# Rounded copy of the hidden block to ScalarE, its low part to VectorE, in the second feed-forward of a two-layer trunk

## The chip, the cores and the metric

The kernel runs as one program on the 8 cores of one Trainium2 chip. Every core computes 64 of the 512 tokens at the end (and more of them earlier, where keys and values of all tokens are needed); the cores exchange nothing. The metric is the device time of the slowest core, in microseconds (us). In what follows PE is TensorE, ACT is ScalarE, DVE is VectorE, POOL is GpSimd and SP is SyncE, whose queue issues the weight loads.

## What is computed

Two layers in float32: attention with a forgetting term and a SwiGLU feed-forward, then a spatial gating mixer and a second SwiGLU feed-forward, and a last normalisation. The change touches the second feed-forward alone:

```
D_MODEL = 1024
FFN_HIDDEN = 2816

def swiglu_ffn(h, w_in, w_out):
    g, u = jnp.split(h @ w_in, 2, axis=-1)
    return (jax.nn.silu(g) * u) @ w_out

x = x + swiglu_ffn(rms_norm(x, ffn_norm_w[i]), ffn_w_in[i], ffn_w_out[i])
```

## The kernel before, in words

**Products in two parts.** PE multiplies float32r, a rounded form of float32. So each operand is split: a high part, the rounded copy, and a low part, what the rounding left out (value minus high). PE adds the products of the parts.

**Weights as items.** The weights come as 106 items of 1 MB (128 partitions x 2048 values), numbered 0 to 105. SP loads them in order, each when its buffer is free. For each item, ACT writes the high part (`hi(n)`, L592, into one of four slots `wh`), and DVE subtracts for the low part (`lo(n)`, L887, `wl<-raw,wh`). In some stages an item is shared: DVE does the first 1536 columns and POOL the last 512 (`share(n)`, L520). PE uses item n when both have done their part, and `hi(n)` waits until PE has used item n - 4.

**The second feed-forward.** Items 73 to 94 are `in1` (two for each of 11 chunks of the hidden layer), items 95 to 105 are `out1`. Items 77 to 103 are shared between DVE and POOL. The last two items are split in four pieces of 512 columns each: DVE does six of these (L873), POOL two (L572). The order of work on each engine is written out by hand as a loop over j = 0 to 10. In pass j, ACT and DVE work on the weights two chunks ahead, items 77 + 2j and 78 + 2j; these two are called item A and item B of the pass below.

- PE, pass j: item 73 + 2j of the chunk (8 matmuls), `fold_block` for the chunk before (L1554, 8 small matmuls that turn the result into bank 0 or 1, gate beside value), item 74 + 2j (8 matmuls).
- ACT, pass j: `hi` of item A; `silu_own(j-1)` (L842) of the gate half; `copy_block` (L798), which copies the finished product of chunk j out of PSUM and waits for PE to finish that chunk; `hi` of item B.
- DVE, pass j: `lo` of item A; `hidden_own(j-1)` (L1203), which multiplies value half by gate into `a2`, a block of 128x128; `lo` of item B.
- POOL, pass j: `share` of item A; `hidden_parts(j-1)`, the rounded copy of `a2` into `aT2[..., 0, :]` (L555) and the subtraction of it from `a2` into `aT2[..., 1, :]` (L557); `share` of item B.

After the loop ACT and DVE go on with items 99 to 105, the block of chunk 10 is handled beside item 99, and PE multiplies `aT2` by the `out1` items. In the profile `aT2` stands as `aT`, `a2` as `a` and `sg2` as `sg`.

Of the kernel before, what the change touches and what calls it, by code (L numbers as in the profile page):

```python
# [140 lines left out]
def ge(eng, sem, value):  # L141

    if value > 0:
        eng.wait_ge(sem, value)


def build_program(nc):
# [19 lines left out]
    with ctx:  # L167
# [288 lines left out]
        def _(pool):  # L456
# [91 lines left out]
                    .then_inc(gl_done, 1)  # L548


            def hidden_parts(j):
                r = slice(2 * j, 2 * j + 2)
                a = a2[:, j % 2, :].rearrange("p (e t) -> p e t", t=OWN)
                pool.wait_ge(a2_done, j + 1)
                nc.gpsimd.tensor_copy(aT2[:, r, 0, :], a).then_inc(ah2_done, 1)  # L555
                pool.wait_ge(ah2_done, j + 1)
                nc.gpsimd.tensor_tensor(aT2[:, r, 1, :], a, aT2[:, r, 0, :].bitcast(F32), ALU.subtract)\  # L557
                    .then_inc(al2_done, 1)

            for j in range(CHUNKS):  # L560
                share(FIRST["in1"] + 2 * j + 4)
                if j >= 1:
                    hidden_parts(j - 1)
                share(FIRST["in1"] + 2 * j + 5)
            for i in range(CHUNKS):
                share(FIRST["out1"] + i + 4)
                if i == 0:
                    hidden_parts(CHUNKS - 1)

            for n, q in POOL_PIECES:  # L570
                pool.wait_ge(w_hi, SPLIT_AT[n] + piece_order(n).index(q) + 1)
# [4 lines left out]
        def _(act):  # L576
# [216 lines left out]
            def copy_block(c, n, b):  # L793

                act.wait_ge(items_used, n)

                ge(act, folded, c - 1)
                nc.scalar.activation(y[:, b, :], bank[4 + b][:, :], ACT.Copy).then_inc(y_copied, 1)  # L798
# [39 lines left out]
            def silu_own(j):  # L838
                act.wait_ge(folded, 4 + j + 1)

                ge(act, a2_done, j - 1)
                nc.scalar.activation(sg2[:, j % 2, :], bank[j % 2][:, 0:P], ACT.Silu).then_inc(silu2_done, 1)  # L842

            for j in range(CHUNKS):
                n = FIRST["in1"] + 2 * j
                hi(n + 4)
                if j == 0:
                    root(5, 1, cols[:, 1, 0:1], cols[:, 0, 0:1])
                else:
                    silu_own(j - 1)  # L850
                copy_block(4 + j, n + 2, j % 2)
                hi(n + 5)
            for i in range(CHUNKS):
                hi(FIRST["out1"] + i + 4)
                if i == 0:
                    silu_own(CHUNKS - 1)

            nc.scalar.activation(cols[:, 0, 0:1], bias[:, 0:1], ACT.Sqrt)
            residual_out(2, N_ITEMS)
# [4 lines left out]
        def _(dve):  # L864
# [334 lines left out]
            def hidden_own(j):  # L1199
                dve.wait_ge(silu2_done, j + 1)  # L1200

                ge(dve, al2_done, j - 1)
                nc.vector.tensor_tensor(a2[:, j % 2, :], bank[j % 2][:, P:2 * P], sg2[:, j % 2, :], ALU.mult)\  # L1203
                    .then_inc(a2_done, 1)

            for j in range(CHUNKS):
                n = FIRST["in1"] + 2 * j
                lo(n + 4)
                if j == 0:
                    dve.wait_ge(summed, 2)  # L1210
                    scale_of(5, 1, bank[3][:, 0:1], r_col[:, 3:4])
                    nc.vector.tensor_scalar(fold_r[:, 1, :], fold[:, :], r_col[:, 3:4], None, ALU.mult)\
                        .then_inc(fold_done, 1)
                else:
                    hidden_own(j - 1)
                lo(n + 5)
            for i in range(CHUNKS):
                lo(FIRST["out1"] + i + 4)
                if i == 0:
                    hidden_own(CHUNKS - 1)  # L1220


            residual_own(2)
# [509 lines left out]
```

## Time and profile before

| | |
|---|---|
| time, median of 3 runs | 481.12 us (480.52 to 482.41) |
| span of the profiled execution, slowest core (core 2) | 461.0 us |
| spans of the 8 cores | 456.9 to 461.0 us |
| PE busy over the span | 408.8 us (89%) |
| DVE, ACT, POOL busy over the span | 344.3, 308.0, 163.7 us |
| POOL busy from 364 to 408 us, and from 408 to 427 us | 41.6 of 44 us, 18.8 of 19 us |
| second feed-forward from item 77's `hi` (355.8 us) to the last low piece on DVE | ends at 451.1 us |

The span goes from the first to the last instruction of a core. For the profiled execution no time but its span is at hand; the median of the runs is 20.1 us above that span, which is what lies around the instructions of the core, and a change of the span is added to the median. All rows below are of core 2. A row of a timeline has the start in us from the span's start, the duration, the engine, the line, the operation with what it writes and reads, and in brackets how long the engine stood idle before it and what ended that. Where identical instructions follow each other, they are merged (x2) and the duration runs from the start of the first to the end of the last. An instruction's duration includes the time in which it stands blocked after it has begun. Consecutive instructions of one engine overlap by some 0.1 us in the records.

### The profile page before, as it was taken

How to read it: one execution, taken by the hardware profiler on the slowest of the kernel's cores; microseconds unless marked ns; L12 is line 12 of the kernel's file. 1: busy time of each engine (PE TensorE's matmuls, PEld its weight loads, DVE VectorE, ACT ScalarE, POOL GpSimd, SP SyncE). 2: the span in 40 equal slices, each digit the busy share in tenths (PEclk: the TensorE clock that was granted, in tenths of full speed). 3: DMA queues.
4: the chain of work that ended last, by engine and by line, in shares of the span. 5: the costliest groups of instructions: out<-in, count | busy, mean ns of one | idle time of the engine just before them, and what ended most of it. 6: DMA issues, size and time to landing. Idle time of an engine off the chain costs nothing.

```text
span 461.0 us, 5095 instructions; the slowest of 8 cores (456.9 to 461.0 us)
## 1 busy us (share of the span) xinstructions
PE 408.8 (89%) x1890; PEld 327.6 (71%) x1890; DVE 344.3 (75%) x325; ACT 308.0 (67%) x334; POOL 163.7 (36%) x106
## 2 busy tenths in 40 slices
PE   5995999999999999999999998599497796969684
PEld 4774778888888877888888876477375675858463
DVE  2559537756676488999988879998487885768795
ACT  4565526767746879877776689496296694858561
POOL 2047000220100000000000023686860399999990
PEclk9997999999999999999999999899798897989997
DMA  7999625921300899999999999999499999889300
GB/s 173 275 319 336 218 106 204 314 92 56 127 1 0 300 318 347 344 347 342 344 343 324 329 341 327 356 338 323 180 285 328 362 316 326 302 287 324 116 0 23
DMA packets 19516, 116.34 MB, mean 252 GB/s; under 512 B 2578, under 2 KB 2979, under 8 KB 6436
## 3 DMA queue, kind: packets, MB, share of 16 engines
q1 hardware_dynamic: 18752, 114.89, 73.6%
q10 hardware_dynamic: 740, 1.12, 0.8%
q8 instruction: 15, 0.25, 0.2%
q14 instruction: 9, 0.07, 0.1%
HBM read 115.75 MB, written 0.26 MB: 252 GB/s over the span
## 4 chain that ended last, share of the span: by engine, by line
PE 55%; POOL 20%; DVE 12%; ACT 5%; DMA 3%; issue 2%; SPq 2%; ACTq 0%; DVEq 0%; POOLq 0%
PE bank L1255 13%; PE bank L1257 13%; PE bank L1256 13%; POOL wl L520 7%; DVE wl L887 4%; DMA raw<-w_v 3%; POOL aT L557 3%; PE bank L1389 3%; ACT wh L592 3%; POOL aT L555 3%; POOL sq L472 2%; PE bank L1410 2%; DVE wl L873 2%; PE bank L1411 2%; PE bank L1382 2%
## 5 line engine op out<-in xcount | busy, mean ns | idle before, releaser
L887 DVE TENSOR_TENSOR wl<-raw,wh 128x2048 fp32r<-128x2048 f32 (+1 forms) x76 | 177.1, 2347 | 40.7 <-ACT wh L592 40.4
L592 ACT ACTIVATE wh<-raw 128x2048 fp32r<-128x2048 f32 x76 | 144.4, 1915 | 42.1 <-PE bank L1257 16.0
L520 POOL TENSOR_TENSOR wl<-raw,wh 128x512 fp32r<-128x512 f32 x26 | 47.8, 1856 | 25.7 <-ACT wh L592 25.7
L1257 PE MATMUL bank<-wh,hT 128*128 128x512 f32 x136 | 53.4, 392 | 0.0
L1256 PE MATMUL bank<-wh,hT 128*128 128x512 f32 x136 | 53.2, 391 | 0.0
L1547 PE MATMUL bank<-wh,hT 128*128 128x512 f32 x120 | 51.7, 431 | 0.0
L1546 PE MATMUL bank<-wl,hT 128*128 128x512 f32 x84 | 37.8, 450 | 11.5 <-POOL wl L520 7.4
L499 POOL CAST hT<-hT 128x1024 fp32r<-128x1024 f32 x1 | 3.0, 3032 | 114.9 <-DVE hT L1079 114.9
L1255 PE MATMUL bank<-wl,hT 128*128 128x512 f32 x92 | 37.0, 402 | 1.8 <-DVE wl L887 1.8
L1546 PEld LDWEIGHTS bank<-wl,hT 128*128 128x128 f32 x84 | 17.6, 210 | 19.0 <-POOL wl L520 9.2
L1257 PEld LDWEIGHTS bank<-wh,hT 128*128 128x128 f32 x136 | 25.5, 188 | 5.8
L1256 PEld LDWEIGHTS bank<-wh,hT 128*128 128x128 f32 x136 | 25.6, 188 | 5.1
L1547 PEld LDWEIGHTS bank<-wh,hT 128*128 128x128 f32 x120 | 25.4, 211 | 5.1
L493 POOL CAST k_hc<-k_hl 64x512 fp32r<-64x512 f32 x8 | 9.1, 1138 | 54.7 <-ACT k_hl L667 54.7
L1255 PE MATMUL bank<-xl,wh 128*128 128x512 f32 x64 | 26.4, 412 | 0.0
L1256 PE MATMUL bank<-xh,wh 128*128 128x512 f32 x64 | 25.2, 394 | 0.0
L1255 PEld LDWEIGHTS bank<-wl,hT 128*128 128x128 f32 x92 | 17.3, 188 | 6.3 <-DVE wl L887 2.4
L1255 PE MATMUL bank<-wl,xh 128*128 128x512 f32 x48 | 20.2, 420 | 0.9 <-DVE wl L873 0.9
L887 DVE TENSOR_TENSOR wl_spare<-raw_spare,wh 128x2048 fp32r<-128x2048 f32 (+1 forms) x7 | 17.4, 2482 | 4.4 <-ACT wh L592 4.4
L1554 PEld LDWEIGHTS bank<-fold_r,y 128*128 128x128 f32 x120 | 16.9, 205 | 4.9 <-issue 3.4
L472 POOL TENSOR_TENSOR sq<-sq 128x2048 f32<-128x2048 f32 (+2 forms) x3 | 11.0, 3679 | 25.7 <-ACT sq L614 25.6
L1256 PE MATMUL bank<-wh,xh 128*128 128x512 f32 x48 | 19.9, 414 | 0.0
(250 smaller groups left out, 959.8 us busy)
## 6 DMA issues: line engine op xcount, KB each, us to landing
raw<-w_in SPq DMA_DIRECT2D x30, 1024.0 KB, 10.4
raw<-w_out SPq DMA_DIRECT2D x15, 1024.0 KB, 12.2
raw<-w_so SPq DMA_DIRECT2D x8, 1024.0 KB, 13.1
raw<-w_sv SPq DMA_DIRECT2D x5, 1024.0 KB, 15.6
raw<-w_su SPq DMA_DIRECT2D x5, 1024.0 KB, 18.8
raw<-w_q SPq DMA_DIRECT2D x4, 1024.0 KB, 24.6
raw<-w_ao SPq DMA_DIRECT2D x4, 1024.0 KB, 5.3
raw_hidden<-w_in SPq DMA_DIRECT2D x4, 1024.0 KB, 7.8
```

The costliest lines, as they stand in the source:

```text
L472: nc.gpsimd.tensor_tensor(sq[:, 0:half, :], sq[:, 0:half, :], sq[:, half:2 * half, :], ALU.add)\
L520: nc.gpsimd.tensor_tensor(piece(lo_of(n), 3), piece(raw_of(n), 3), piece(hi_of(n), 3).bitcast(F32), ALU.subtract).then_inc(w_lo_pool, 1)
L555: nc.gpsimd.tensor_copy(aT2[:, r, 0, :], a).then_inc(ah2_done, 1)
L557: nc.gpsimd.tensor_tensor(aT2[:, r, 1, :], a, aT2[:, r, 0, :].bitcast(F32), ALU.subtract)\
L592: nc.scalar.activation(hi_of(n), raw_of(n), ACT.Copy).then_inc(w_hi, 1)
L887: nc.vector.tensor_tensor(lo_of(n)[:, c], raw_of(n)[:, c], hi_of(n)[:, c].bitcast(F32), ALU.subtract)\
L1255: nc.tensor.matmul(out_, a[0], b[1], start=start, stop=False)
L1256: nc.tensor.matmul(out_, a[0], b[0], start=False, stop=False)
L1257: return nc.tensor.matmul(out_, a[1], b[0], start=False, stop=stop)
L1546: nc.tensor.matmul(out_, lhs(kk), piece(lo_of(n), k), start=kk == 0, stop=False)
L1547: ins = nc.tensor.matmul(out_, lhs(kk), piece(hi_of(n), k), start=False, stop=kk == KD - 1)
L1554: ins = nc.tensor.matmul(octo(bank[b])[:, i, :], y[:, b, i * P:(i + 1) * P], fold_r[:, r, :], start=True, stop=True)
```

## The change

`hidden_parts` is taken out of POOL's list. Its rounded copy becomes `hidden_own_high` on ACT, an activation with Copy that waits for `a2` of the same block, in pass j between `copy_block` and `hi` of item B. Its subtraction becomes `hidden_own_low` on DVE, in pass j after `lo` of item B. For the last block both stand after item 99. The wait of `hidden_own` for the low part of two blocks before falls away, as DVE now does both in order. What is computed stays the same.

```
--- before
+++ after
@@ POOL @@
-            def hidden_parts(j):
-                r = slice(2 * j, 2 * j + 2)
-                a = a2[:, j % 2, :].rearrange("p (e t) -> p e t", t=OWN)
-                pool.wait_ge(a2_done, j + 1)
-                nc.gpsimd.tensor_copy(aT2[:, r, 0, :], a).then_inc(ah2_done, 1)
-                pool.wait_ge(ah2_done, j + 1)
-                nc.gpsimd.tensor_tensor(aT2[:, r, 1, :], a, aT2[:, r, 0, :].bitcast(F32), ALU.subtract)\
-                    .then_inc(al2_done, 1)
-
             for j in range(CHUNKS):
                 share(FIRST["in1"] + 2 * j + 4)
-                if j >= 1:
-                    hidden_parts(j - 1)
                 share(FIRST["in1"] + 2 * j + 5)
             for i in range(CHUNKS):
                 share(FIRST["out1"] + i + 4)
-                if i == 0:
-                    hidden_parts(CHUNKS - 1)
@@ ACT @@
+            def hidden_own_high(j):
+                act.wait_ge(a2_done, j + 1)
+                nc.scalar.activation(aT2[:, 2 * j:2 * j + 2, 0, :], a2[:, j % 2, :].rearrange("p (e t) -> p e t", t=OWN),
+                                     ACT.Copy).then_inc(ah2_done, 1)
+
             for j in range(CHUNKS):
...
                     silu_own(j - 1)
                 copy_block(4 + j, n + 2, j % 2)
+                if j >= 1:
+                    hidden_own_high(j - 1)
                 hi(n + 5)
             for i in range(CHUNKS):
                 hi(FIRST["out1"] + i + 4)
                 if i == 0:
                     silu_own(CHUNKS - 1)
+                    hidden_own_high(CHUNKS - 1)
@@ DVE @@
             def hidden_own(j):
                 dve.wait_ge(silu2_done, j + 1)
 
-                ge(dve, al2_done, j - 1)
                 nc.vector.tensor_tensor(a2[:, j % 2, :], bank[j % 2][:, P:2 * P], sg2[:, j % 2, :], ALU.mult)\
                     .then_inc(a2_done, 1)
+
+            def hidden_own_low(j):
+                dve.wait_ge(ah2_done, j + 1)
+                nc.vector.tensor_tensor(aT2[:, 2 * j:2 * j + 2, 1, :], a2[:, j % 2, :].rearrange("p (e t) -> p e t", t=OWN),
+                                        aT2[:, 2 * j:2 * j + 2, 0, :].bitcast(F32), ALU.subtract).then_inc(al2_done, 1)
...
                 else:
                     hidden_own(j - 1)
                 lo(n + 5)
+                if j >= 1:
+                    hidden_own_low(j - 1)
             for i in range(CHUNKS):
                 lo(FIRST["out1"] + i + 4)
                 if i == 0:
                     hidden_own(CHUNKS - 1)
+                    hidden_own_low(CHUNKS - 1)
```

How the instructions stand in a row on ACT, before, from `hi` of item A of pass 1 to `hi` of item B of pass 2 (`wh_51` are the four slots of high parts, `raw_49` the loaded weights, `y_111` the copy of PE's product, `sg2_115` the gate half):

```order
L592 ACTIVATE wh_51<-raw_49 128x2048 [waits w_loaded_4,items_used]
L842 ACT_TABLE_LOAD
L842 ACTIVATE sg2_115<-bank0 128x128 [waits folded]
L798 ACTIVATE y_111<-bank5 128x512 [waits folded,items_used]
L592 ACTIVATE wh_51<-raw_49 128x2048 [waits w_loaded_5,items_used]
L592 ACTIVATE wh_51<-raw_49 128x2048 [waits w_loaded_6,items_used]
L842 ACTIVATE sg2_115<-bank1 128x128 [waits folded]
L798 ACTIVATE y_111<-bank4 128x512 [waits folded,items_used]
L592 ACTIVATE wh_51<-raw_49 128x2048 [waits w_loaded_7,items_used]
```

and the same stretch on ACT after the change:

```order
L579 ACTIVATE wh_51<-raw_49 128x2048 [waits w_loaded_4,items_used]
L829 ACT_TABLE_LOAD
L829 ACTIVATE sg2_115<-bank0 128x128 [waits folded]
L785 ACTIVATE y_111<-bank5 128x512 [waits folded,items_used]
L833 ACTIVATE aT2_95<-a2_116 128x2x64 [waits a2_done]
L579 ACTIVATE wh_51<-raw_49 128x2048 [waits w_loaded_5,items_used]
L579 ACTIVATE wh_51<-raw_49 128x2048 [waits w_loaded_6,items_used]
L829 ACTIVATE sg2_115<-bank1 128x128 [waits folded]
L785 ACTIVATE y_111<-bank4 128x512 [waits folded,items_used]
L833 ACTIVATE aT2_95<-a2_116 128x2x64 [waits a2_done]
L579 ACTIVATE wh_51<-raw_49 128x2048 [waits w_loaded_7,items_used]
```

One instruction that waits for `a2` now stands ahead of every `hi` of an item B, and with it ahead of all that ACT does after.

On DVE, before, from `lo` of the two items before the first block to the items of pass 2:

```order
L887 TENSOR_TENSOR wl_50<-raw_49,wh_51 128x1536 [waits w_hi] x2
L1203 TENSOR_TENSOR a2_116<-bank0,sg2_115 128x128 [waits silu2_done]
L887 TENSOR_TENSOR wl_50<-raw_49,wh_51 128x1536 [waits w_hi] x2
L1203 TENSOR_TENSOR a2_116<-bank1,sg2_115 128x128 [waits silu2_done]
L887 TENSOR_TENSOR wl_50<-raw_49,wh_51 128x1536 [waits w_hi] x2
```

and the same on DVE after the change:

```order
L882 TENSOR_TENSOR wl_50<-raw_49,wh_51 128x1536 [waits w_hi] x2
L1197 TENSOR_TENSOR a2_116<-bank0,sg2_115 128x128 [waits silu2_done]
L882 TENSOR_TENSOR wl_50<-raw_49,wh_51 128x1536 [waits w_hi]
L1202 TENSOR_TENSOR aT2_95<-a2_116,aT2_95 128x2x64 [waits ah2_done]
L882 TENSOR_TENSOR wl_50<-raw_49,wh_51 128x1536 [waits w_hi]
L1197 TENSOR_TENSOR a2_116<-bank1,sg2_115 128x128 [waits silu2_done]
L882 TENSOR_TENSOR wl_50<-raw_49,wh_51 128x1536 [waits w_hi]
```

The subtraction of the block stands between `lo` of item B and `lo` of the next item A; the product `a2` keeps its place behind `lo` of item A.

On POOL, before, over passes 0 to 3:

```order
L520 TENSOR_TENSOR wl_50<-raw_49,wh_51 128x512 [waits w_hi] x3
L555 CAST aT2_95<-a2_116 128x2x64 [waits a2_done]
L557 TENSOR_TENSOR aT2_95<-a2_116,aT2_95 128x2x64 [waits ah2_done]
L520 TENSOR_TENSOR wl_50<-raw_49,wh_51 128x512 [waits w_hi] x2
L555 CAST aT2_95<-a2_116 128x2x64 [waits a2_done]
L557 TENSOR_TENSOR aT2_95<-a2_116,aT2_95 128x2x64 [waits ah2_done]
L520 TENSOR_TENSOR wl_50<-raw_49,wh_51 128x512 [waits w_hi] x2
```

and on POOL after the change, where only the shares are left:

```order
L520 TENSOR_TENSOR wl_50<-raw_49,wh_51 128x512 [waits w_hi] x8
L520 TENSOR_TENSOR wl_hidden0_134<-raw_hidden0_125,wh_51 128x512 [waits w_hi]
L520 TENSOR_TENSOR wl_hidden1_135<-raw_hidden1_126,wh_51 128x512 [waits w_hi]
L520 TENSOR_TENSOR wl_50<-raw_49,wh_51 128x512 [waits w_hi]
L520 TENSOR_TENSOR wl_spare_136<-raw_spare_127,wh_51 128x512 [waits w_hi]
```

The shares follow each other with nothing between them.

## Rows read from the trace of the kernel before

**Rows 1.** The page: busy time of each engine, and the chain by engine.

```profile
PE 408.8 (89%) x1890; PEld 327.6 (71%) x1890; DVE 344.3 (75%) x325; ACT 308.0 (67%) x334; POOL 163.7 (36%) x106
PE 55%; POOL 20%; DVE 12%; ACT 5%; DMA 3%; issue 2%; SPq 2%; ACTq 0%; DVEq 0%; POOLq 0%
```

**Rows 2.** The chain in order of time, merged: start, us, engine, what.

```profile
365.95 5.64 POOL wl L520 x2
371.91 1.86 POOL aT L557
...
434.20 2.77 POOL wl_spare L520
```

**Rows 3.** Groups by line and form, 364 to 452 us: busy, mean ns, idle before.

```profile
L887 DVE TENSOR_TENSOR wl<-raw,wh 128x1536 fp32r<-128x1536 f32 x21 | 45.0, 2158 | 13.2 <-ACT wh L592 13.1
L520 POOL TENSOR_TENSOR wl<-raw,wh 128x512 fp32r<-128x512 f32 x21 | 41.2, 1976 | 6.5 <-ACT wh L592 6.5
L592 ACT ACTIVATE wh<-raw 128x2048 fp32r<-128x2048 f32 x21 | 39.7, 1915 | 6.9 <-PE bank L1411 5.1 <-PE bank L1547 1.8
...
L557 POOL TENSOR_TENSOR aT<-a,aT 128x128 fp32r<-128x128 f32 x11 | 16.4, 1494 | 0.9
...
L555 POOL CAST aT<-a 128x128 fp32r<-128x128 f32 x11 | 12.3, 1121 | 0.0
...
L798 ACT ACTIVATE y<-bank 128x512 f32<-128x512 f32 x11 | 6.6, 600 | 12.2 <-PE bank L1547 12.2
```

**Rows 4.** Timeline of ACT in pass 0 and pass 1.

```profile
363.98 3.71 ACT L592 ACTIVATE wh<-raw 128x2048 fp32r<-128x2048 f32 x2
...
369.00 0.28 ACT L842 ACTIVATE sg<-bank 128x128 f32<-128x128 f32 x1
369.17 0.59 ACT L798 ACTIVATE y<-bank 128x512 f32<-128x512 f32 x1
369.65 1.92 ACT L592 ACTIVATE wh<-raw 128x2048 fp32r<-128x2048 f32 x1
```

**Rows 5.** Timeline of DVE over the same time.

```profile
365.91 1.76 DVE L887 TENSOR_TENSOR wl<-raw,wh 128x1536 fp32r<-128x1536 f32 x1 [1.25 <-ACT wh L592]
...
367.72 2.72 DVE L887 TENSOR_TENSOR wl<-raw,wh 128x1536 fp32r<-128x1536 f32 x1
370.36 0.28 DVE L1203 TENSOR_TENSOR a<-bank,sg 128x128 f32<-128x128 f32 x1
```

**Rows 6.** Timeline of DVE, then of POOL, 425 to 431 us.

```profile
425.12 1.81 DVE L887 TENSOR_TENSOR wl<-raw,wh 128x1536 fp32r<-128x1536 f32 x1
426.86 2.81 DVE L887 TENSOR_TENSOR wl_spare<-raw_spare,wh 128x1536 fp32r<-128x1536 f32 x1
...
425.28 2.77 POOL L520 TENSOR_TENSOR wl<-raw,wh 128x512 fp32r<-128x512 f32 x1
428.02 2.79 POOL L520 TENSOR_TENSOR wl_hidden<-raw_hidden,wh 128x512 fp32r<-128x512 f32 x1
```

**Rows 7.** Timelines in the mixer, 300 us: a share, and a tiny DVE instruction.

```profile
300.70 1.28 POOL L520 TENSOR_TENSOR wl<-raw,wh 128x512 fp32r<-128x512 f32 x1 [4.93 <-ACT wh L592]
...
300.55 0.16 DVE L894 SCALAR_TENSOR_TENSOR cols<-cols 128x1 f32<-128x1 f32 x1
300.75 1.26 DVE L895 SCALAR_TENSOR_TENSOR rstd<-cols 128x1 f32<-128x1 f32 x1
```

**Rows 8.** Timelines of POOL and DVE at 412.9 to 417 us, and at 392.5 us.

```profile
412.88 2.52 POOL L520 TENSOR_TENSOR wl<-raw,wh 128x512 fp32r<-128x512 f32 x2
...
414.16 2.87 DVE L887 TENSOR_TENSOR wl<-raw,wh 128x1536 fp32r<-128x1536 f32 x1 [4.17 <-ACT wh L592]
...
392.51 1.76 DVE L887 TENSOR_TENSOR wl<-raw,wh 128x1536 fp32r<-128x1536 f32 x1 [0.57 <-ACT wh L592]
...
392.58 2.84 POOL L520 TENSOR_TENSOR wl_hidden<-raw_hidden,wh 128x512 fp32r<-128x512 f32 x1
```

**Rows 9.** Timeline of DVE at the end of the split, then of the last loads.

```profile
441.89 9.19 DVE L873 TENSOR_TENSOR wl<-raw,wh 128x512 fp32r<-128x512 f32 x6
...
419.80 5.07 SPq L428 DMA_DIRECT2D raw<-w_out  x8
```

**Rows 10.** Stretches: us, then PE, PEld, DVE, ACT and POOL busy, granted clock, DMA share, GB/s.

```profile
386.00:390.00 4.00, 4.00 (x10) 3.13 (x11) 0.42 (x1) 2.40 (x2) 3.92 (x5) 0.50 0.90 291
392.00:395.00 3.00, 3.00 (x15) 2.41 (x14) 1.96 (x2) 1.84 (x4) 2.92 (x3) 1.00 0.97 336
```

## The prediction, made before the changed kernel was run

> **What bounds the kernel now.** I read the page first. PE is busy for 89% of the span and POOL for 36%, yet POOL carries 20% of the chain that ended last [rows 1]. The chain in order of time shows where: from 366 to 437 us it runs on POOL without a break, over shares of weights and over the two instructions on the hidden block that the change takes away [rows 2]. The groups of that stretch say how long they take: 11 rounded copies at 1.12 us and 11 subtractions at 1.49 us, 28.7 us of POOL in all, while DVE stands idle 13.2 us waiting for ACT, and ACT's copy of PE's product 12.2 us waiting for PE [rows 3]. So POOL is late, PE waits for POOL, and ACT waits for PE.
>
> Then I read the timelines for why POOL is slow. A share runs 1.28 us when nothing disturbs it [rows 7] and a DVE `lo` of 1536 columns 1.76 us [rows 5]. Where both want to run, they alternate: `lo` from 425.12 to 426.93; the share begun at 425.28 ends at 428.05, 1.12 us after that; the `lo` begun at 426.86 ends at 429.67, 1.62 us after the share; the next share ends 1.14 us after that [rows 6]. So one `lo` and one share take 1.13 + 1.62 = 2.75 us, never side by side. Both are subtractions of two tensors in SBUF. The product `a2` reads one operand from PSUM and isn't held (0.28 us) [rows 5].
>
> **What goes.** POOL loses 22 instructions. Their 28.7 us are mostly waits for DVE's turn. Pass by pass POOL takes from the end of `share` of item 78 (371.59) to that of item 98 (434.20, where the next row starts) 62.6 us for 10 passes, 6.26 each [rows 2, 5]. Two rounds of the port alone would be 2 x 2.75 = 5.5 us [rows 6]. That is the most that the removal can give: 0.76 us x 10 = 7.6 us.
>
> **What comes, by itself.** ACT gets 11 copies of 128x128. None is in the trace; from above it is the gate activation of the same size out of PSUM, 0.28 us [rows 4], from below nothing. I take 0.28. DVE gets 11 subtractions of 128 columns with both inputs in SBUF. Undisturbed, the `a2` product of that size takes 0.28, some 0.2 net of the overlap [rows 5]; behind a share it is held until the share ends, as the DVE instruction of one column was (1.26 us where its neighbour took 0.16; it ends 0.03 us after the share) [rows 7]. By itself that is at most 0.5 us of ACT and DVE per pass, and neither is full.
>
> **What comes, by its place.** The copy on ACT waits for `a2` of the block. On DVE `a2` is queued behind `lo` of item A, which waits for ACT's `hi` of item A. And on ACT `hi` of item B, and everything after it, is queued behind the copy. So ACT can no longer run ahead: `hi` A, `lo` A, `a2`, copy, `hi` B, `hi` of the next A form a closed chain. I walk one period from the end of `hi` B, t = 0, both helpers idle:
> - DVE `lo` B: release 0.03, 1.76 [rows 5]: ends at 1.79. POOL's share of B is held and ends 1.16 later: 2.95 [rows 6, 8].
> - ACT `hi` of the next A ends at 1.81 [rows 4]; DVE's subtraction, queued behind `lo` B, is held by the share: 2.95 + 0.03 + 128 columns at 1.62/1536 us = 3.1 [rows 6, 7].
> - POOL's share of A was begun at 2.9, DVE's `lo` A can be begun only at 3.0. The share goes first: 3.1 + 1.14 = 4.25. `lo` A: + 1.62 = 5.87 [rows 6].
> - `a2`: + 0.2 = 6.07. Copy on ACT: 0.02 + 0.28 = 6.37. `hi` B: 1.92 less 0.1 of overlap: 8.2 us [rows 4, 5].
>
> A period of **8.2 us** against 6.26. That POOL goes first at the third step rests on the stamps: a share begun at 414.14 went ahead of a `lo` begun at 414.16, and a `lo` begun at 392.51 ahead of a share begun at 392.58 [rows 8]; who begins first goes first. The Trainium skill says the same (SBUF — State Buffer, Who interferes with whom: the issue order decides who blocks), and by it alone the sum below would be the 8.2 us one; without it the case where DVE goes first is open.
>
> **The sum.** In pass 1 `a2` ends at 370.64, the copy would end at 370.94, `hi` B at 372.76 in place of 371.57 [rows 4, 5]. Nine periods later, 372.8 + 9 x 8.2, item 98 is done at 446.6. Then one more period with the last block (8.2), `lo` of item 100 1.79, three rounds of 2.75 to item 103, then three POOL pieces of 1.13 and six DVE pieces at a third of 1.62 plus 0.03, 6.8: together 25.0. The last low piece ends at 471.6; before it ended at 451.08 [rows 9]. What follows it is the same. The span of the profiled execution becomes 461.0 + 20.5 = 481.5, and the median of the runs, 20.1 above the span, **501.6 us**.
>
> What else could be late in these periods: a chunk on PE is 16 matmuls and the fold, some 4.6 us at the full clock, so PE waits 3.6 us per pass. After such a wait of 3.5 us its clock was granted at 0.50 (1.2 GHz) for some microseconds, then at 1.00 (2.4 GHz) [rows 10]; a chunk wholly at the lower level would be near 8.2 us, so PE could add 0 to 0.2 us to a period, up to 2 us in all. The loads keep a lead: the last were issued by 424.9, 17 us before DVE's first piece of those items at 441.9, and slower passes only lengthen it [rows 9].
>
> **The rivals.**
> (1) *DVE goes first.* If DVE's `lo` A takes the port straight behind its own small subtraction, POOL's share doesn't stand in the chain: 3.1 + 1.66 = 4.76 for the end of `lo` A, a period of 7.1 us. Item 98 is done at 436.7, the end at 436.7 + 7.1 + 10.0 + 6.8 = 460.6, 9.5 later than before: 490.6 us. For it: the margin at the third step is 0.1 us, and no row shows a DVE instruction this short between a `lo` and a waiting share. A mixture lies between.
> (2) *The port is free.* If POOL's share is never in the way of DVE, the period is 1.79 + 0.2 + 1.66 + 0.2 + 0.3 + 1.82 = 6.0, the end 1.9 earlier: 479.2 us, no change to be told. Against it: each `lo` and share in rows 6 holds the other.
> (3) *The relief pays: faster.* The copy on ACT costs nothing as long as `a2` is finished before ACT's copy of PE's product is; that one stood idle 12.2 us for PE [rows 3], and there the wait for `a2` would be hidden. Then the 7.6 us of POOL come back whole: 473.5 us. It decides at `lo` A ending within some 0.7 us of the end of `hi` A. Against it: that idle time is POOL's lateness passed on through PE, and goes with it; where ACT wasn't waiting, `a2` of pass 1 ended 0.9 us after the copy of the product had (370.64 against 369.76) even with the older queue [rows 4, 5]. The Trainium skill points this way (Perfetto Trace Analysis, Optimizing GPSIMD Operations: prefer the other engines where possible); no row of this trace shows such a move.
> (4) *PE joins in*, as above: 503.5 us.
>
> **How the numbers follow.** 8.2 us periods 0.62; DVE first, or a mixture 0.21; PE joins in 0.09; port free 0.03; relief 0.05. The likeliest gives 501.6. The range takes in the first three: from 489, just under rival 1, to 506, 2.5 us above rival 4 for what the walk rounds off nine times over. A change of 0.5% is about what a measurement of this kernel can tell from none: faster by more 0.05, within 0.03, slower by more 0.92.
>
> **What would show it.** Right: the chain of waits in 370 to 455 us goes through ACT and DVE in turn, ACT's new copy has an idle time before it of some 3 us in each pass, released by `a2`; POOL is busy for about 5 of 8 us and no longer on the chain except for a share between the subtraction and `lo` A; starts of the new copy are 8.2 us apart; the tail from item 100 on is as before or shorter. If they are 7.1 apart and `lo` A starts without being held, rival 1 holds. If the copy has no idle time before it and the product copy still waits for PE, the chain that I walked doesn't bind, and rival 3 holds. A span that grows elsewhere than between 370 and 455 us would prove the whole argument wrong.

## The result: 4.3% slower

The changed kernel takes 501.1 us (median of 6 runs, 499.0 to 517.4), the kernel before 480.9 us (median of 6). The ratio is 1.043, 95% interval 1.035 to 1.051. Ratios, here and below, leave out slow executions: those in which one die's cores ran over 1% longer at a lower granted clock, or whose time is over 1.5% above the kernel's fastest. The profiled execution took 502.0 us with a span of 500.3 us on its slowest core, core 6. All rows of this section are of that core.

The page, busy time of each engine and the chain by engine (before: [rows 1]):

```profile
PE 438.5 (88%) x1890; PEld 353.4 (71%) x1890; DVE 360.7 (72%) x336; ACT 310.3 (62%) x345; POOL 140.1 (28%) x84
PE 56%; DVE 26%; ACT 8%; DMA 3%; issue 3%; SPq 1%; POOL 1%; ACTq 0%; DVEq 0%; POOLq 0%
```

POOL had 20% of the chain and has 1%; DVE goes from 12% to 26% and ACT from 5% to 8%. The load left POOL and the path left it too, and yet the path became longer. The groups of 384 to 490 us show how (before: [rows 3]):

```profile
L520 POOL TENSOR_TENSOR wl<-raw,wh 128x512 fp32r<-128x512 f32 x21 | 48.6, 2330 | 40.3 <-ACT wh L579 40.3
L882 DVE TENSOR_TENSOR wl<-raw,wh 128x1536 fp32r<-128x1536 f32 x21 | 48.3, 2309 | 20.5 <-ACT wh L579 20.4
L579 ACT ACTIVATE wh<-raw 128x2048 fp32r<-128x2048 f32 x21 | 39.0, 1898 | 0.0
...
L1202 DVE TENSOR_TENSOR aT<-a,aT 128x128 fp32r<-128x128 f32 x11 | 13.9, 1262 | 0.4 <-ACT aT L833 0.4
...
L1556 PE MATMUL bank<-fold_r,y 128*128 128x64 f32 x85 | 12.6, 296 | 17.3 <-ACT y L785 17.3
...
L785 ACT ACTIVATE y<-bank 128x512 f32<-128x512 f32 x10 | 5.9, 589 | 1.2 <-PE bank L1549 1.2
...
L833 ACT ACTIVATE aT<-a 128x128 fp32r<-128x128 f32 x11 | 3.4, 310 | 36.2 <-DVE a L1197 36.2
```

The new copy (last row) works 3.4 us and waits 36.2 us for DVE's product. Everyone then waits for ACT: POOL 40.3 us, DVE 20.4, PE 17.3 in its folds. ACT no longer waits for PE (1.2 us against 12.2 before). The small subtraction lasts 1.26 us on average for some 0.2 us of work: it stands behind POOL's share.

One period, in the chain in order of time:

```profile
405.72 1.93 ACT wh L579
407.65 0.02 issue
407.67 1.76 DVE wl L882
409.43 1.27 DVE aT L1202
410.70 2.75 DVE wl_hidden L882
413.45 0.21 DVE a L1197
413.66 0.02 issue
413.69 0.02 ACT aT L833
...
413.90 1.90 ACT wh L579
```

and the timelines of DVE, POOL and ACT over it:

```profile
407.67 1.76 DVE L882 TENSOR_TENSOR wl<-raw,wh 128x1536 fp32r<-128x1536 f32 x1 [2.33 <-ACT wh L579]
409.35 1.35 DVE L1202 TENSOR_TENSOR aT<-a,aT 128x128 fp32r<-128x128 f32 x1
410.62 2.83 DVE L882 TENSOR_TENSOR wl_hidden<-raw_hidden,wh 128x1536 fp32r<-128x1536 f32 x1
413.37 0.28 DVE L1197 TENSOR_TENSOR a<-bank,sg 128x128 f32<-128x128 f32 x1
...
407.72 2.84 POOL L520 TENSOR_TENSOR wl<-raw,wh 128x512 fp32r<-128x512 f32 x1 [4.18 <-ACT wh L579]
410.52 1.32 POOL L520 TENSOR_TENSOR wl_hidden<-raw_hidden,wh 128x512 fp32r<-128x512 f32 x1
...
405.72 1.92 ACT L579 ACTIVATE wh<-raw 128x2048 fp32r<-128x2048 f32 x1
407.54 1.89 ACT L579 ACTIVATE wh<-raw_hidden 128x2048 fp32r<-128x2048 f32 x1
409.34 0.26 ACT L829 ACTIVATE sg<-bank 128x128 f32<-128x128 f32 x1
409.50 0.59 ACT L785 ACTIVATE y<-bank 128x512 f32<-128x512 f32 x1
413.69 0.31 ACT L833 ACTIVATE aT<-a 128x128 fp32r<-128x128 f32 x1 [3.60 <-DVE a L1197]
```

Read it with the walk beside it. Item B's `lo` ends at 409.43, POOL's share of B at 410.56. DVE's small subtraction begins at 409.35, is held and ends at 410.70. POOL's share of the next item A begins at 410.52, DVE's `lo` of it at 410.62; the share goes first and ends at 411.84, the `lo` at 413.45, 1.61 us after it. Then product, copy, `hi` of B. ACT has stood idle from 410.09 to 413.69, 3.60 us.

**The stretch that tells.** One number will serve for all runs: from the start of ACT's rounding of item 78 to the end of DVE's last low piece. In the changed kernel these are the first start and the last end of these two rows (ACT, then DVE):

```profile
382.25 3.70 ACT L579 ACTIVATE wh<-raw 128x2048 fp32r<-128x2048 f32 x2
...
486.35 3.57 DVE L868 TENSOR_TENSOR wl<-raw,wh 128x512 fp32r<-128x512 f32 x4
```

489.9 - 382.25 = 107.7 us, and 107.6 to 107.7 us on each of the 8 cores. Before it was 451.08 - 363.98 = 87.1 us [rows 4, 9], 87.1 to 87.8 us over the cores. The change costs 20 us, all of it here.

Core 6's span grew by more (457.4 to 500.3 us). Most of the other part lies ahead of the change. Up to item 78 this execution took 382.3 us where core 6 of the profile before took 360.0, with a mean granted clock of PE of 0.88 over this part. It is not the change's work: timed beside each other the two kernels differ by 501.1 - 480.9 = 20.2 us, which is the stretch alone, and e7 below shows both things again. Behind the last low piece the changed kernel takes 10.2 to 11.7 us over the cores, where it took 9.9 to 10.0.

### The profile page after: what moved, and what is told of

It reads as the page before. It is cut to its first block, busy times and chain, and to the rows that moved or that the text cites. A ratio compares the mean times of both kernels' runs of the same rounds, so it can differ in the third digit from the quotient of the medians.

```text
span 500.3 us, 5086 instructions; the slowest of 8 cores (492.0 to 500.3 us)
## 1 busy us (share of the span) xinstructions
PE 438.5 (88%) x1890; PEld 353.4 (71%) x1890; DVE 360.7 (72%) x336; ACT 310.3 (62%) x345; POOL 140.1 (28%) x84
## 4 chain that ended last, share of the span: by engine, by line
PE 56%; DVE 26%; ACT 8%; DMA 3%; issue 3%; SPq 1%; POOL 1%; ACTq 0%; DVEq 0%; POOLq 0%
DVE wl L882 14%; PE bank L1257 13%; PE bank L1258 13%; PE bank L1259 13%; ACT wh L579 6%; PE bank L1391 3%; DMA raw<-w_v 3%; DVE aT L1202 3%; PE bank L1412 2%; DVE wl_hidden L882 2%; PE bank L1413 2%; PE bank L1548 2%; DVE wl_spare L882 2%; PE bank L1549 2%; PE bank L1384 1%
## 5 line engine op out<-in xcount | busy, mean ns | idle before, releaser
L882 DVE TENSOR_TENSOR wl<-raw,wh 128x2048 fp32r<-128x2048 f32 (+1 forms) x76 | 183.8, 2425 | 58.2 <-ACT wh L579 57.8
L520 POOL TENSOR_TENSOR wl<-raw,wh 128x512 fp32r<-128x512 f32 x26 | 54.9, 2128 | 65.9 <-ACT wh L579 65.9
L1259 PE MATMUL bank<-wh,hT 128*128 128x512 f32 x136 | 57.6, 424 | 0.0
L1258 PE MATMUL bank<-wh,hT 128*128 128x512 f32 x136 | 57.6, 424 | 0.0
L1549 PE MATMUL bank<-wh,hT 128*128 128x512 f32 x120 | 53.8, 448 | 0.0
L1548 PE MATMUL bank<-wl,hT 128*128 128x512 f32 x84 | 38.9, 463 | 4.5 <-DVE fold_r L1129 4.2
L1257 PE MATMUL bank<-wl,hT 128*128 128x512 f32 x92 | 39.7, 432 | 1.1 <-DVE wl L882 1.1
L1556 PE MATMUL bank<-fold_r,y 128*128 128x64 f32 x120 | 18.0, 300 | 21.3 <-ACT y L785 17.3
L1556 PEld LDWEIGHTS bank<-fold_r,y 128*128 128x128 f32 x120 | 17.3, 216 | 25.6 <-issue 25.0
L1259 PEld LDWEIGHTS bank<-wh,hT 128*128 128x128 f32 x136 | 28.8, 212 | 5.9
L1258 PEld LDWEIGHTS bank<-wh,hT 128*128 128x128 f32 x136 | 28.8, 212 | 5.2
L1549 PEld LDWEIGHTS bank<-wh,hT 128*128 128x128 f32 x120 | 26.8, 224 | 5.7
L1548 PEld LDWEIGHTS bank<-wl,hT 128*128 128x128 f32 x84 | 18.8, 224 | 11.4 <-DVE fold_r L1129 4.6
L833 ACT ACTIVATE aT<-a 128x128 fp32r<-128x128 f32 x11 | 3.4, 310 | 36.2 <-DVE a L1197 36.2
L1257 PEld LDWEIGHTS bank<-wl,hT 128*128 128x128 f32 x92 | 19.2, 209 | 5.8 <-ACT v L767 1.5
L1257 PE MATMUL bank<-wl,xh 128*128 128x512 f32 x48 | 21.5, 447 | 0.8 <-DVE ss L942 0.8
```

Of the source, the lines that this page charges most:

```text
L520: nc.gpsimd.tensor_tensor(piece(lo_of(n), 3), piece(raw_of(n), 3), piece(hi_of(n), 3).bitcast(F32), ALU.subtract).then_inc(w_lo_pool, 1)
L882: nc.vector.tensor_tensor(lo_of(n)[:, c], raw_of(n)[:, c], hi_of(n)[:, c].bitcast(F32), ALU.subtract)\
L1257: nc.tensor.matmul(out_, a[0], b[1], start=start, stop=False)
L1258: nc.tensor.matmul(out_, a[0], b[0], start=False, stop=False)
L1259: return nc.tensor.matmul(out_, a[1], b[0], start=False, stop=stop)
L1548: nc.tensor.matmul(out_, lhs(kk), piece(lo_of(n), k), start=kk == 0, stop=False)
```

## The experiments

A table first. The stretch is as above, over all cores; the period is the time from the end of item 80's rounding to that of item 98's, a ninth of it. The ratio is that of the times to the kernel before on the same chip, with its 95% interval. By the 2% that count as a difference here, only the changed kernel (and e7, which is the same) is slower for certain; smaller differences rest on their intervals and, more, on the stretch.

| kernel | stretch, us | period, us | ratio |
|---|---|---|---|
| before | 87.1 to 87.8 | 5.86 to 6.06 | 1 |
| changed | 107.6 to 107.7 | 8.18 | 1.043 (1.035 to 1.051) |
| e1, copy behind `hi` B | 84.3 to 85.4 | 5.64 | 0.9974 (0.9964 to 0.9985) |
| e2, product ahead of `lo` A | 86.0 to 87.2 | 6.05 | 1.0024 (1.0006 to 1.0042) |
| e3, copy alone moved | 94.8 to 94.9 | 6.90 | 1.0185 (1.0160 to 1.0211) |
| e4, wait alone | 92.4 to 92.6 | 6.69 | 1.0121 (1.0105 to 1.0137) |
| e5, subtraction behind the next product | 94.8 to 94.9 | 6.90 | 1.0161 (1.0140 to 1.0182) |
| e6, changed, no shares for items 77 to 98 | 97.2 to 97.4 | 7.09 | one run |
| e7, changed again | 107.7 | 8.18 | 1.0422 (1.0379 to 1.0464) |
| e8, e1 and the last copy behind item 100 | 82.0 to 83.1 | 5.63 | 0.9897 (0.9873 to 0.9920) |
| e9, subtraction alone moved | 87.7 to 87.9 | 5.60 to 5.66 | none |
| e10, e8 without any share | 69.6 to 75.3 | 4.79 to 5.32 | none |
| e11, before without any share | 69.4 to 75.6 | 4.63 to 5.33 | none |
| e12, the same again | 75.1 to 75.5 | 5.27 to 5.31 | 1.009 (1.005 to 1.013), see below |

### e1: is it the place of the copy, or the work?

```diff
-                if j >= 1:
-                    hidden_own_high(j - 1)
                 hi(n + 5)
+                if j >= 1:
+                    hidden_own_high(j - 1)
```

> The changed kernel with one move: ACT's rounded copy of the block stands behind the rounding of item B instead of ahead of it. All work is on the same engines as in the changed kernel. Chain theory (it is the wait for the product, placed ahead of item B's rounding, that costs): ACT can round item B while DVE is still at item A, the period falls from 8.2 us to what the port between DVE and POOL needs, 2 x 2.75 us and 0.2 to 0.3 for the small subtraction, 5.7 to 6.0 us; from item 78's rounding to the last low piece 107.7 us fall to some 82 to 84 (87.1 before the change), the time to 475 to 478. Rival (the moved work itself costs, on engines that have no room): 107 us and 500 us stay.

462.2 us against 463.6: the loss is gone, with the same instructions on the same engines. The copy still waits, but behind item B (ACT, then DVE, of core 3):

```profile
403.50 1.91 ACT L579 ACTIVATE wh<-raw 128x2048 fp32r<-128x2048 f32 x1
406.56 0.31 ACT L833 ACTIVATE aT<-a 128x128 fp32r<-128x128 f32 x1 [1.15 <-DVE a L1197]
...
404.59 1.75 DVE L882 TENSOR_TENSOR wl<-raw,wh 128x1536 fp32r<-128x1536 f32 x1
406.26 0.28 DVE L1197 TENSOR_TENSOR a<-bank,sg 128x128 f32<-128x128 f32 x1
406.46 2.65 DVE L882 TENSOR_TENSOR wl<-raw,wh 128x1536 fp32r<-128x1536 f32 x1
```

DVE runs without a gap, as item B's high part was written while it was at item A. The rival "the work itself costs" is out. The period, 5.64 us, came a little under the 5.7 to 6.0 that were expected, but the stretch only some 2 to 3 us under that of before and above the expected 82 to 84: the copy of the last block still stood ahead of item 100, which e8 takes up.

### e2: product ahead of item A's low part

```diff
                 n = FIRST["in1"] + 2 * j
+                if j >= 1:
+                    hidden_own(j - 1)
                 lo(n + 4)
...
-                else:
-                    hidden_own(j - 1)
                 lo(n + 5)
```

The product of the last block moves likewise.

> The changed kernel with one move on DVE: the product of the block stands ahead of the low part of item A instead of behind it. ACT's list is that of the changed kernel, with the copy ahead of item B's rounding. Chain theory: the product no longer waits for item A's subtraction (up to 2.8 us with the share ahead of it), so the copy finds it some 1 us after ACT gets there; the period is set by the port, 5.7 to 6.2 us, the stretch from item 78 to the last low piece some 82 to 86 us, the time 475 to 479. Rival (any wait of ACT for DVE at this place costs the same): over 100 us for the stretch and 495 to 501.

The rows of core 0 (ACT, then DVE) show the product ahead of item A's `lo`, and ACT waiting 0.84 us in place of 3.60:

```profile
407.78 0.31 ACT L833 ACTIVATE aT<-a 128x128 fp32r<-128x128 f32 x1 [0.84 <-DVE a L1197]
...
407.46 0.28 DVE L1197 TENSOR_TENSOR a<-bank,sg 128x128 f32<-128x128 f32 x1
407.67 5.39 DVE L882 TENSOR_TENSOR wl<-raw,wh 128x1536 fp32r<-128x1536 f32 x2
```

464.2 us, a ratio of 1.002. ACT's list is that of the changed kernel, and 19 of its 20 us are gone. So neither the copy on ACT nor its place there costs by itself; it is that `lo` of item A stood between ACT and what ACT waits for. The hoped for gain below the kernel before did not come (86.0 to 87.2 where 82 to 86 were expected).

### e3: the copy alone on ACT

```diff
+            def hidden_low(j):
+                pool.wait_ge(ah2_done, j + 1)
+                nc.gpsimd.tensor_tensor(...)  # the subtraction, as in before
...
                 share(FIRST["in1"] + 2 * j + 4)
+                if j >= 1:
+                    hidden_low(j - 1)
                 share(FIRST["in1"] + 2 * j + 5)
...
-                if j >= 1:
-                    hidden_own_low(j - 1)
```

The last lines are DVE's, whose product waits for POOL's subtraction again, as in the kernel before.

> One part of the change alone: the rounded copy goes to ACT, in the same place as in the changed kernel, the subtraction stays on POOL. Chain theory: the closed chain is there, but no small subtraction stands on DVE between items B and A, so DVE's turn on the port comes before POOL's second share: 2.95 + 1.62 = 4.57 for item A, 0.2 product, 0.3 copy, 1.82 for item B: a period of 6.9 to 7.0 us; the stretch from item 78 to the last low piece 95 us, the time 489. Rival (the copy with its wait is the whole of the loss, the subtraction's place nothing): 107 us, 501.

The period is 6.90 us, within the 6.9 to 7.0 that the walk gave without a small subtraction on DVE. Against the changed kernel's 8.18 it says that 1.3 us of each period come from the subtraction.

### e4: the wait alone

```diff
                 copy_block(4 + j, n + 2, j % 2)
+                if j >= 1:
+                    act.wait_ge(a2_done, j)
                 hi(n + 5)
```

The last block has the same wait behind item 99.

> The kernel before with one wait more: ACT waits for the product of the block ahead of item B's rounding, at the place where the changed kernel has its copy; copy and subtraction stay on POOL. Chain theory: the wait alone closes the chain, 4.57 + 0.2 + 1.85 = a period of 6.6 to 6.7 us against 6.26 before; POOL fits its four instructions in (6.5 us); the stretch from item 78 to the last low piece 91 to 92 us against 87.1, the time 485. Rival (a wait costs nothing while POOL is the late engine): 87 us, 481.

469.2 against 463.6 us, with no work moved at all: a period of 6.69 us, as expected, and a stretch of 92.4 to 92.6 where 91 to 92 were expected. The timeline of ACT on core 1 shows the wait ahead of each item B, one period (6.69 us) apart:

```profile
391.40 1.92 ACT L592 ACTIVATE wh<-raw_hidden 128x2048 fp32r<-128x2048 f32 x1 [2.31 <-DVE a L1206]
...
398.09 1.92 ACT L592 ACTIVATE wh<-raw_spare 128x2048 fp32r<-128x2048 f32 x1 [2.32 <-DVE a L1206]
```

So the loss splits into a wait (6.69), the copy itself (to 6.90) and the subtraction at its place (to 8.18).

### e5: the subtraction one pass later

```diff
                 else:
                     hidden_own(j - 1)
+                if j >= 2:
+                    hidden_own_low(j - 2)
                 lo(n + 5)
-                if j >= 1:
-                    hidden_own_low(j - 1)
```

The product waits again for the subtraction of two blocks before, and the last two subtractions stand behind item 99 and the last product.

> The changed kernel with one move on DVE: the small subtraction of a block stands one pass later, directly behind the product of the next block, instead of between the low parts of items B and A. The work on every engine is that of the changed kernel, and ACT's copy stays ahead of item B's rounding. Chain theory with its third step (the small subtraction hands DVE's turn on the port to POOL's second share, which then stands inside the chain): DVE's turn after the first share goes to item A, 4.57 + 0.2 + 0.3 + 1.82 = a period of 6.9 us against 8.18; the stretch from item 78 to the last low piece 95 us against 107.7, time about 472 on a chip where the kernel before takes 463.6. Rival (the 1.3 us are the small subtraction's own work and waiting, wherever it stands): 8.2 us and 107 us stay.

485.8 against 478.3 us (this chip runs the kernel before at 478.3), a period of 6.90 as expected. DVE on core 5:

```profile
415.73 1.76 DVE L882 TENSOR_TENSOR wl_spare<-raw_spare,wh 128x1536 fp32r<-128x1536 f32 x1 [1.08 <-ACT wh L579]
417.53 2.70 DVE L882 TENSOR_TENSOR wl<-raw,wh 128x1536 fp32r<-128x1536 f32 x1
420.16 0.28 DVE L1198 TENSOR_TENSOR a<-bank,sg 128x128 f32<-128x128 f32 x1
420.36 1.17 DVE L1203 TENSOR_TENSOR aT<-a,aT 128x128 fp32r<-128x128 f32 x1
```

The small subtraction still is held for a microsecond, but now behind the product, where ACT doesn't wait for it. The chain holds one share less: it is not the 0.2 us of work that cost 1.3 us per period, but that it used up DVE's turn ahead of item A. This shows the third step of the walk.

### e6: no shares in the passes

```diff
-SHARED = [..., *range(FIRST["in1"] + 4, N_ITEMS - 2)]
+SHARED = [..., *range(FIRST["out1"] + 4, N_ITEMS - 2)]
```

> The changed kernel, but DVE writes the low parts of items 77 to 98 whole, and POOL's shares begin at item 99; nothing is left out of the computation. Chain theory: without POOL on the port the chain is the bare sum, 2.3 for item B, 0.2 for the subtraction, 2.2 for item A, 0.2 product, 0.3 copy, 1.82 for item B: a period of 7.0 to 7.1 us although DVE does a third more of the weights; the stretch from item 78 on 97 us, time 474 on a chip where before takes 463.6. Rival (DVE's load is the bound, the port doesn't matter): each item 0.53 us longer on DVE, a period over 9.2 us, over 115 us for the stretch.

The stretch is 97.3 us and the period 7.09 us, as expected (488.8 us in its one run). DVE does a third more per item, and the chain is 1.1 us per period shorter. This was the first sign that POOL's help with the weights takes more than it gives.

### e7: the changed kernel once more

No edit.

> The changed kernel itself, beside the others of this call, since its earlier profile had a lower granted clock ahead of item 77 than the profile of the kernel before. If the change works only from item 79 on, the stretch from item 78 to the last low piece is 107.7 us again (87.1 to 87.8 before), the part ahead of it is as long as before (some 362 us), and the time is 463.6 + 20.3 = 484. If the change slowed the earlier stages too, the part ahead of item 78 is some 375 us again, and the time near 498.

The stretch is 107.7 us to a tenth, and the ratio again 1.042. The part ahead of item 78 took 371 to 378 us and the time was 498.2, both as in the second case of the expectation, but not for its reason: the kernel before took 478.3 us beside it, so everything was some 15 us longer here than beside e1 to e4, where the kernel before took 463.6 us. What differs is the granted clock ahead of item 77, where PE is busy almost without a break. Stretches of this kernel's slowest core, 4, then the same of core 6 of the first profile before:

```profile
160.00:265.00 105.00, 104.11 (x421) 85.71 (x420) 87.45 (x73) 75.00 (x70) 0.00 (x0) 0.84 1.00 334
```

```profile
160.00:265.00 105.00, 103.84 (x467) 83.85 (x466) 94.16 (x83) 82.17 (x80) 2.18 (x1) 1.00 1.00 337
```

PE is busy in both, at a mean granted clock of 0.84 and of 1.00, and does 421 and 467 matmuls. The second feed-forward doesn't feel it: its stretch is the same in both executions of the changed kernel.

### e8: the last copy, too

```diff
                 if i == 0:
                     silu_own(CHUNKS - 1)
+                if i == 1:
                     hidden_own_high(CHUNKS - 1)
```

made to the kernel of e1. On DVE the last subtraction moves behind item 100 in the same way.

> The kernel with ACT's copy behind item B's rounding, and the last block treated likewise: its copy behind the rounding of item 100, its subtraction behind item 100's low part. In the first of these kernels ACT took 9.0 us from the end of item 98 to that of item 100, since the copy of the last block still stood ahead of item 100. Chain theory: this stall goes (9.0 to some 6 us); the stretch from item 78 to the last low piece falls from 84.3 to 85.4 to 81 to 83 us, the time to 459 to 461 where the kernel before takes 463.6. Rival (the port is full there anyway, the stall is covered by POOL's backlog): no change, 84 to 85 us, 462.

473.4 against 478.3 us, 1.0% under the kernel before, where e1 was 0.3% under it. The time from item 98 to item 100 on ACT falls from 9.0 to 5.2 us, and the stretch to 82.0 to 83.1. What bounds it now is seen in one row of stretches (core 1; columns as in [rows 10]):

```profile
388.00:438.00 50.00, 43.98 (x219) 34.59 (x218) 50.00 (x35) 40.38 (x44) 31.38 (x18) 1.00 1.00 337
```

DVE is busy for all 50 us, with the time in which it is held counted in. The change's idea is worth 1% when the copy doesn't stand ahead of a rounding.

### e9: the subtraction alone on DVE

The POOL loop keeps the rounded copy, DVE has the subtraction as in the changed kernel, ACT is as before.

> The other part of the change alone: the subtraction goes to DVE, in the place that it has in the changed kernel, the rounded copy stays on POOL. ACT waits for nothing new. Chain theory: no closed chain over ACT; the port bounds the pass, 2 x 2.75, 0.15 for the subtraction, 0.15 to 0.3 for the copy: 5.8 to 6.0 us; the stretch from item 78 to the last low piece 84 to 87 us against 87.1, the time within 0.6% of the kernel before. Rival (the subtraction on DVE is a good part of the loss by itself): over 92 us, 1% or more slower.

The stretch is 87.7 to 87.9 us, that of the kernel before within half a us, where 84 to 87 were expected. ACT's period is shorter, 5.60 to 5.66 us, but from item 100's rounding to the last low piece 22.3 to 23.1 us go by, against 20.3 to 20.4: DVE and POOL are further behind ACT at the end. The times (median 483.0 against 486.1 us) don't contradict it, but the clocks of that chip's cores differed too much between runs for a ratio. This part of the change does no harm to the stretch alone; it costs inside the chain that the copy closes.

### e10, e11 and e12: without POOL's shares

```diff
-SHARED = [*range(FIRST["su"], FIRST["su"] + 6), *range(FIRST["in1"] + 4, N_ITEMS - 2)]
+SHARED = [*range(FIRST["su"], FIRST["su"] + 6)]
-POOL_PIECES = [(N_ITEMS - 2, 3), (N_ITEMS - 1, 1)]
+POOL_PIECES = []
```

made to the kernel of e8 (e10) and to the kernel before (e11, e12).

> The kernel with the copy behind item B's and item 100's rounding, and DVE writing all low parts from item 77 on, the last pieces too; POOL does nothing in the second feed-forward. Port theory: with the chain open, the pass was bound by the port at 5.64 us, and of the 2.75 us of an item POOL's 512 columns take 1.13 where DVE reads them in 0.53; without POOL an item costs 2.2 us, the pass 2 x 2.2 + 0.4 = 4.8 to 5.1 us (ACT 4.9, PE 4.6), each of the last eight pieces 0.6. The stretch from item 78 to the last low piece falls to 69 to 74 us (82 to 83.1 with the shares, 87.1 before), 3 to 4% under the kernel before. Rival (POOL's help is worth what it takes, DVE becomes the bound): 83 us or more. Second rival (the loads run out: their lead was 9 us at the end): 76 us or more, ACT waiting for loads.

> The kernel before with the one difference that DVE writes all low parts from item 77 on, the last pieces too; POOL keeps the rounded copies and the subtractions of the blocks and does nothing else there. Port theory: 2 x 2.2 for the items, 0.2 for the product, 0.15 + 0.3 of port for POOL's two small instructions: a pass of 5.0 to 5.3 us, the stretch from item 78 on 70 to 76 us: nearly the whole of the gain comes from the shares and the place of copy and subtraction matters little. Rival (POOL's small instructions are what holds DVE and PE up): 84 us or more, and only moving them helps.

> The kernel before without any share of POOL from item 77 on, again, for an interval: its first timing fell on a chip whose dies differed too much for one. From the profile of that run the stretch from item 78 to the last low piece is 69.4 us on cores with a high granted clock and 75.2 to 75.6 on the others, against 87.1 to 87.8 before. Port theory: 12 to 18 us less than the kernel before, a ratio of 0.962 to 0.975. Rival (PE at its lower granted clock takes back what the port gives): a ratio over 0.98.

Both kernels bring the stretch to 69.4 to 69.8 us on the cores with a full clock, some 17 to 18 us less than before, and to some 75 us on the others, and e11 does so with copies and subtractions left on POOL. Both had a median of 471.3 us, beside 486.1 for the kernel before, with clocks too unlike for a ratio. The second rival of e10 is out: ACT waits for no load there in the passes, and on the slower cores it waits for PE. DVE and POOL in e11, core 0:

```profile
384.43 2.37 DVE L887 TENSOR_TENSOR wl<-raw,wh 128x2048 fp32r<-128x2048 f32 x1
386.73 0.28 DVE L1203 TENSOR_TENSOR a<-bank,sg 128x128 f32<-128x128 f32 x1
386.93 2.35 DVE L887 TENSOR_TENSOR wl_spare<-raw_spare,wh 128x2048 fp32r<-128x2048 f32 x1
```

```profile
384.74 2.39 POOL L557 TENSOR_TENSOR aT<-a,aT 128x128 fp32r<-128x128 f32 x1
387.08 2.35 POOL L555 CAST aT<-a 128x128 fp32r<-128x128 f32 x1
```

A whole item costs DVE 2.37 us, some 2.3 with the overlap, where `lo` and share together took 2.75 [rows 6]. POOL's small instructions are still held for 2.4 us each, but nobody waits for them. In two rows of stretches, core 0 and core 3 of e11, the next bounds show:

```profile
369.00:410.00 41.00, 41.00 (x215) 34.57 (x214) 41.00 (x26) 38.59 (x37) 36.54 (x16) 1.00 1.00 332
```

```profile
372.00:413.00 41.00, 41.00 (x190) 35.56 (x189) 37.55 (x23) 33.61 (x33) 15.44 (x14) 0.81 0.99 329
```

PE has no gap left in either; with a granted clock of 0.81 in place of 1.00 it does 190 matmuls in place of 215, and this is the 75 us. At 0.81 DVE has gaps (37.55 of 41 us), so PE is the late engine. At 1.00 DVE is as full as PE, and these rows don't tell which of the two bounds. The Trainium skill (TensorE: Matmul & The Clock Gate, Seeing it yourself) tells of such a level, 13/16, taken by a whole die; here the level agrees (0.81), but cores 0 and 3 are of one die.

The lower clock in this stretch isn't the work of the missing shares alone. In e9, with the shares in, it shows on six of the eight cores, and there it costs nothing, as PE has gaps to spare (core 2, then core 5 of e9):

```profile
372.00:440.00 68.00, 53.94 (x264) 42.39 (x264) 64.88 (x43) 50.68 (x43) 48.37 (x35) 1.00 0.84 278
372.00:440.00 68.00, 60.57 (x255) 49.34 (x254) 65.96 (x43) 48.84 (x43) 48.08 (x33) 0.80 0.76 256
```

The expectation of e12 is not confirmed by its ratio. It is 1.009 (1.005 to 1.013), over the 0.98 from which the rival was to hold, not the 0.962 to 0.975 expected. It compares unlike clocks, though: for the kernel before it takes the two runs of 467.4 and 468.3 us, in which no core was under 0.90, and for e12 runs with cores at 0.86. Over all runs the medians are 471.9 us (8 runs) against 485.7 (12 runs on the same chip), 13.8 us or 2.8% less. Among cores at like mean granted clocks, e12's spans have a median of 450.4 us against 462.8 at 0.91 to 0.92, and of 469.5 against 482.6 at 0.85 to 0.87: 12 and 13 us less. Cores at 0.94 and more were rare in e12, but e10 and e11 had 22 of them: 441 us against 460 for the kernel before on their chip, 19 us less. That agrees with the stretches: 17 to 18 us are saved where this stage has the full clock, and at 0.81 PE takes back some 6 of them, which is a part of what the rival said. I take 12 to 13 us as what e12 saves, an estimate from spans of cores and not from a ratio of times; for a chip with the full clock throughout no run shows it.

## Why the prediction was right, and where it was not

**The closed chain** (`hi` A, `lo` A, `a2`, copy, `hi` B): shown by the change itself (36.2 us of waiting ahead of the copy), by e4 (the wait alone), by e1 and e2 (the chain opened at either end).

**The period of 8.2 us**: 8.18 measured, on all cores of two executions. The third step, on which it hung, is shown by its row and by e5. The rule of the Trainium skill (SBUF — State Buffer, Who interferes with whom) says that issue order decides who blocks, and the trace agrees: the share that begins 0.10 us ahead of DVE's `lo` holds it.

**The sum**: the end of the last low piece at 471.6 after a start of item 78 at 363.98 is a stretch of 107.6 us; it was 107.7. Each of its parts came out, too: 8.8 us up to the end of item 80's rounding (8.9 measured), nine periods (73.8, 73.6 measured), and 25.0 from item 98 on (25.2). From item 100 on the tail is shorter than before, as forecast (17.0 against 20.3 us), but what follows the last low piece is not the same: 0.3 to 1.8 us longer.

**"20.1 us, which is what lies around the instructions"**: wrong. Around the slowest core's instructions lie 1.7 us (502.02 against 500.3). The profile before was of an execution with a higher granted clock in the first 360 us than the timed runs, whose spans must have been near 479 (480.9 less 1.7). The time came out right all the same because the added stretch doesn't depend on the clock, so a difference could be added to either. That is luck in part: had the change lain where PE is the late engine, this would have been an error of the size of the effect. For the same reason the last sign of being wrong, a span that grows elsewhere than between 370 and 455 us, came up literally (22.3 us ahead of item 78 on core 6) and meant nothing: it compared profiles taken at different clocks.

**The relief of POOL, "7.6 us at most"**: mis-sized. With the chain opened, e1 gives 2 to 3 us of stretch and e8 4 to 6. The price of a pass before was taken from POOL's own rows; ACT went at 5.9 us per pass in that time, and what counts is how soon the last items come.

**Copy on ACT 0.28, its wait some 3 us, POOL busy 5 of 8 us**: 0.31, 3.60, and 4.2 of 8.2. Small misses. The wait follows from the walk itself: `a2` ends at 6.07, and gate and product copy, 0.66 us behind `hi` of item A at 1.81, leave ACT free from 2.47 on, which makes 3.6 us. The period isn't touched by it.

**The rivals.** (1) DVE first: never seen; in each of the nine periods, on all cores, the share began 0.1 us ahead of `lo`. (2) The port free: e6 comes nearest, with the port free but whole items on DVE, 7.09 us. (3) The relief pays: no; ACT's idle time ahead of the product copy went from 12.2 to 1.2 us with the change, so there was nothing left to hide the copy's wait in, as argued against it. (4) PE joins in: no; PE waited 17.3 us for ACT, and all periods are 8.2 us.

**What the prediction did not see** was the larger thing in the same rows. [Rows 6] say 2.75 us for an item in two parts, and [rows 5] let one work out 2.3 for the whole on DVE (1.76 us for 1536 columns of 2048). I used the 2.75 as a given and not as a choice. The Trainium skill points to it (GPSIMD Engine Reference, Engine selection: for elementwise work VectorE, GpSimd being about twice as slow with two inputs); the rows agree, 1.13 us of the port for POOL's 512 columns against 0.54 for the same on DVE.

## What to carry to other kernels

Before an instruction is moved to an engine with room, look at what it waits for and at what stands behind it in that engine's order: a copy of 0.3 us put ahead of the rounding that feeds its own producer cost 20 us, and the same copy one place later cost nothing. Work that two engines do in turns is a help only if the sum of their turns is shorter than what one of them needs alone: here it was 2.75 us against 2.3. When a profile and the timed runs differ in length, find out where before adding the difference.

## What was not expected of the hardware

- A DVE subtraction of 128 columns between two large ones costs 1.3 us of a chain for 0.2 us of work, as DVE and POOL take turns here, one instruction each, the short one too (a period of 8.18 us against 6.90 in e5).
- Beside e9 to e12 the mean granted clock of a core over a run lay mostly near 0.96, 0.91 or 0.86, and the cores of a pair (0 and 1, 2 and 3, 4 and 5, 6 and 7) went together. In the profile of e11 the second feed-forward ran at 1.00 on the two cores near 0.96 and at 0.81 on the six near 0.91.
- The kernel before took 463.6, 478.3 and 486.1 us as medians on three chips, and 485.7 us some 40 minutes later on the chip of the 463.6. So neither times of different chips nor times of one chip at different hours can be compared. The stretch can where PE isn't late: for the changed kernel it was 107.6 to 107.7 us on all cores of both profiles, at unlike clocks ahead of it.
